# Padding the small products of an mLSTM and attention block to the whole matrix array

**Trace summary.** The page is one execution under the profiler, slowest core; times in us unless marked ns, Lnnn a source line. Parts: engine busy times, 40 slices in busy tenths (PEclk is TensorE's granted clock), DMA queues, the critical chain, the costliest instruction groups (busy, mean ns, idle before and its releaser), DMA issues.

```text
span 990.6 us, 13176 instructions
## 1 busy us (share of the span) xinstructions
PE 983.1 (99%) x4816; PEld 814.8 (82%) x4816; DVE 652.9 (66%) x808; ACT 422.9 (43%) x868; POOL 667.2 (67%) x529
## 2 busy tenths in 40 slices
PE   9999999999999999999999999999999999999998
PEld 7898888878888888888888888888888888888887
DVE  5596345569843696958757485866748577674485
ACT  5542155467622665525243342524334352433440
POOL 0164466626784328978868777877877787887792
PEclk9999999999999999999999999999999999999999
DMA  8634435541321002121121121122112112112213
GB/s 294 211 85 81 110 79 138 138 164 33 108 65 32 22 22 85 54 64 43 43 86 44 43 73 55 43 60 68 43 43 85 43 43 80 48 42 62 78 58 134
DMA packets 103592, 76.87 MB, mean 78 GB/s; under 512 B 30696, under 2 KB 83944, under 8 KB 103528
## 3 DMA queue, kind: packets, MB, share of 16 engines
q1 hardware_dynamic: 102168, 75.00, 25.2%
q10 hardware_dynamic: 1360, 1.02, 0.4%
HBM read 68.15 MB, written 7.36 MB: 76 GB/s over the span
## 4 chain that ended last, share of the span: by engine, by line
PE 90%; DVE 3%; DMA 2%; ACT 1%; SPq 1%; issue 1%; POOL 0%; ACTq 0%; DVEq 0%
PE banks L878 29%; PE banks L880 28%; PE banks L879 28%; DMA x_in<-in_x 1%; PE banks L1065 1%; PE banks L891 1%; PE banks L968 1%; ACT prob L1582 1%; PE banks L1040 1%; PE banks L980 0%; DMA rstd_b<-rstd_rows 0%; PE banks L1027 0%; DMA rstd_rows<-rpadT 0%; PE banks L990 0%; PE banks L953 0%
## 5 line engine op out<-in xcount | busy, mean ns | idle before, releaser
L808 POOL TENSOR_TENSOR wr_lo<-wr_raw,wr_hi 128x512 fp32r<-128x512 f32 x231 | 319.0, 1412 | 27.1 <-ACT wr_hi L1394 21.9
L802 POOL TENSOR_TENSOR wr_raw<-wr_raw,wr_raw 128x512 f32<-128x512 f32 x132 | 193.6, 1471 | 132.3 <-PE banks L880 72.7
L878 PE MATMUL banks<-hf_hi,wr_hi 128*128 128x512 f32 x616 | 240.2, 390 | 0.0
L879 PE MATMUL banks<-hf_lo,wr_hi 128*128 128x512 f32 x616 | 239.8, 389 | 0.0
L880 PE MATMUL banks<-hf_hi,wr_lo 128*128 128x512 f32 x616 | 239.8, 389 | 0.0
L1394 ACT ACTIVATE wr_hi<-wr_raw 128x512 fp32r<-128x512 f32 x231 | 136.6, 625 | 165.0 <-POOL wr_raw L802 106.0
L2246 DVE TENSOR_TENSOR x<-banks,x 128x1024 f32<-128x1024 f32 x138 | 168.8, 1225 | 51.5 <-PE banks L880 35.2
L878 PE MATMUL banks<-w_hi,actT_hi 128*128 128x512 f32 (+1 forms) x384 | 147.1, 383 | 0.9 <-POOL w_lo L739 0.8
L880 PE MATMUL banks<-w_hi,actT_lo 128*128 128x512 f32 (+1 forms) x384 | 143.3, 373 | 0.0
L879 PE MATMUL banks<-w_lo,actT_hi 128*128 128x512 f32 (+1 forms) x384 | 143.0, 372 | 0.0
L878 PEld LDWEIGHTS banks<-hf_hi,wr_hi 128*128 128x128 f32 x616 | 115.7, 188 | 24.4 <-issue 0.4
(11 more groups left out here) (206 smaller groups left out, 1201.5 us busy)
## 6 DMA issues: line engine op xcount, KB each, us to landing
wr_raw<-in_w_up SPq DMA_DIRECT2D x46, 256.0 KB, 3.2
wr_raw<-in_w_gate SPq DMA_DIRECT2D x44, 256.0 KB, 3.4
wr_raw<-in_w_down SPq DMA_DIRECT2D x44, 256.0 KB, 3.1
w_raw<-in_w_in SPq DMA_DIRECT2D x32, 256.0 KB, 3.6
x_in<-in_x SPq DMA_DIRECT2D x4, 1024.0 KB, 13.1
w_raw<-in_w_out SPq DMA_DIRECT2D x16, 256.0 KB, 2.7
x<-in_x SPq DMA_DIRECT2D x8, 512.0 KB, 6.1
out<-x SPq DMA_DIRECT2D x16, 256.0 KB, 2.1
```

Source lines behind the costliest of these rows:

```text
L802: nc.gpsimd.tensor_tensor(wr_raw[slot(q, f)][:, :], wr_raw[slot(q, a)][:, :], wr_raw[slot(q, b)][:, :], ALU.subtract).then_inc(wsum, 1)
L808: nc.gpsimd.tensor_tensor(wr_lo[s][:, :], wr_raw[s][:, :], wr_hi[s][:, :].bitcast(F32), ALU.subtract).then_inc(wf_lo, 1)
L878: nc.tensor.matmul(ps, x_hi, wh, start=first, stop=False, skip_group_check=more)
L879: nc.tensor.matmul(ps, x_hi, wl, start=False, stop=False, skip_group_check=more)
```

**Old kernel.**

- time, median of 3 runs: 992.05 us (991.84 to 992.35)
- the profiled execution: its own time / its span: 992.37 us / 990.6 us
- PE busy: 983.1 us, 99% of the span, 4816 matrix instructions
- DVE busy: 652.9 us, 66%
- ACT busy: 422.9 us, 43%
- POOL busy: 667.2 us, 67%
- chain of waits, by engine: PE 90%, DVE 3%, DMA 2%, ACT 1%, SPq 1%, issue 1%
- granted TensorE clock: 1.00 of full speed in all windows read

**Computes.**

```python
h = rms_norm(x, g_mix)
aq, ak, av, mq, mk, mv, mo, mi, mf = split(h @ w_in)
# attention: 8 query heads, 2 key/value heads of 64, chunks of 64 tokens, window of 2 chunks
att = sliding_window_attention(rms_norm(aq), rms_norm(ak), av, sinks, slopes)
# mLSTM: 4 heads, query/key width 64, value width 128, run over the sequence
mq, mk = silu(causal_dwconv(concat(mq, mk)))
num = inter * (q @ state) + ((q @ k.T) * decay) @ v       # den: the same with a column of ones for v
mh = sigmoid(mo) * num / maximum(abs(den), exp(-m))
state = a_old * state + (k * w).T @ v                     # carried from one piece to the next
x = x + concat(rms_norm(att, g_att), rms_norm(mh, g_ml)) @ w_out
h2 = rms_norm(x, g_ffn)
x = x + (silu(h2 @ w_gate) * (h2 @ w_up)) @ w_down
```

**Modification.** Every product on half of the array is replaced by one on the whole of it, for two heads or two key/value heads at once. Zeros keep the two heads apart.

- mLSTM scores: queries are copied into a tile `qz`, with zeros in the other head's 64 rows.
- mLSTM states: one tile per pair of heads, [128, 2 x 129], with zeros off the diagonal blocks.
- mLSTM updates: full [128, 2 x 129] products per pair, of which the diagonal blocks are read.
- Attention scores: two key tiles, one per key/value head, each with zeros in the other head's rows.
- Attention values: value tiles of 192 columns, with zeros in the middle 64. The two key/value heads accumulate into one region of the result.

DVE makes the padded copies, sets the zeros, and updates the state with four operations on 64 partitions in place of two on 128. The values are moved by six DMAs on SP's queue in place of two on ACT's. The rows of `w_out` and of `g_att` are taken in the new order of heads. Some tiles lie elsewhere, so the wait for the value DMAs also stands ahead of the first eviction of transposed probabilities, and the load of `g_row` comes later.

```diff
 def mlstm_scores(t):
-    for h in range(MH):
-        rows = slice((h % 2) * DK, (h % 2 + 1) * DK)
-        last = nc.tensor.matmul(bank[4 + h % 2][:, (h // 2) * P:(h // 2 + 1) * P],
-                                qkT[rows, 2 + h // 2, a], qkT[rows, h // 2, a], start=True, stop=True)
+    pe.wait_ge(qz_ready, t + 1)
+    for pair in range(MH // 2):
+        last = nc.tensor.matmul(bank[4 + pair][:, 0:2 * P], qkT[:, 2 + pair, a],
+                                qz[:, pair, :, :].rearrange("p i n -> p (i n)"), start=True, stop=True)
...
 def mlstm_states(t):
     for pair in range(MH // 2):
-        for i in range(2):
-            rows = slice(i * DK, (i + 1) * DK)
-            last = nc.tensor.matmul(bank[6 + i][:, value_region(pair)], qi[rows, pair, :],
-                                    cst[rows, pair, :], start=False, stop=pair == 1,
-                                    skip_group_check=True)
+        last = nc.tensor.matmul(bank[6 + pair][:, 0:2 * (DV + 1)], qi[:, pair, :],
+                                cst[pair][:, :], start=False, stop=True,
+                                skip_group_check=True)
...
 def mlstm_updates(t):
-    for h in range(MH):
-        rows = slice((h % 2) * DK, (h % 2 + 1) * DK)
-        last = nc.tensor.matmul(bank[3][rows, (h // 2) * (DV + 1):(h // 2 + 1) * (DV + 1)],
-                                kw[t % 2][:, h, :], mvx[:, t, h, :], start=True, stop=True)
+    for pair in range(MH // 2):
+        heads = slice(2 * pair, 2 * pair + 2)
+        last = nc.tensor.matmul(bank[2 + pair][:, 0:2 * (DV + 1)],
+                                kw[t % 2][:, heads, :].rearrange("p h d -> p (h d)"),
+                                mvx[:, t, heads, :].rearrange("p h d -> p (h d)"), start=True, stop=True)
...
 def att_scores(t):
+    if t == 0:
+        pe.wait_ge(v_zero, 1)
     q = qT[t % 2]
-    for c2 in range(2):
+    for c2, done in ((0, s_c0), (1, s_c1)):
         start = t * P + c2 * CHUNK
         for b in range(2):
-            o = (c2 * 2 + b) * P
-            for kv, done in ((0, s_kv0), (1, s_kv1)):
-                rows = slice(kv * HD, (kv + 1) * HD)
-                last = nc.tensor.matmul(bank[4 + kv][:, o:o + P], q[rows, 2 * b + c2, :],
-                                        kT[rows, start:start + P], start=True, stop=True)
+            o = bank[4 + c2][:, :].rearrange("p (v m n) -> p m v n", v=KV, m=2)[:, b]
+            last = nc.tensor.matmul(o, q[:, 2 * b + c2, :], kTz[:, :, start:start + P],
+                                    start=b == 0, stop=b == 1, skip_group_check=True)
...
 def att_values(t):
+    o = bank[2][:, :].rearrange("p (e c n) -> p c e n", e=4, c=2)
     for c2 in range(2):
         for kv in range(KV):
-            for i2 in range(2):
-                rows = slice(i2 * HD, (i2 + 1) * HD)
-                b0 = kv * 4 + c2 * 2
-                rhs = pT[t % 2][:, b0:b0 + 2, i2 * CHUNK:(i2 + 1) * CHUNK]
-                o = bank[2][rows, kv * 2 * P:(kv + 1) * 2 * P].rearrange("p (b n) -> p b n", b=2)
-                last = nc.tensor.matmul(o[:, :, c2 * CHUNK:(c2 + 1) * CHUNK], v, rhs,
-                                        start=True, stop=True)
+            b0 = kv * 4 + c2 * 2
+            rhs = pT[t % 2][:, b0:b0 + 2, :].rearrange("p b n -> p (b n)")
+            last = nc.tensor.matmul(o[:, c2], vz[c2][:, t, kv * HD:kv * HD + P], rhs,
+                                    start=kv == 0 and c2 == 0, stop=kv == 1 and c2 == 1,
+                                    skip_group_check=True)
...
+def padded_queries(t):
+    if t >= 1:
+        dve.wait_ge(sc_done, t)
+    a = slice(t * P, (t + 1) * P)
+    for i in range(2):
+        rows = slice(i * DK, (i + 1) * DK)
+        ins = V_.tensor_copy(qz[rows, :, i, :], qkT[rows, 0:2, a])
...
     dve.wait_ge(cup_done, tt + 1)
-    step(V_.scalar_tensor_tensor(cst[:, 0, :], cst[:, 0, :], aold2[:, tt, 0:1],
-                                 bank[3][:, 0:DV + 1], ALU.mult, ALU.add))
...
+    for h in range(MH):
+        rows = slice((h % 2) * DK, (h % 2 + 1) * DK)
+        c = value_columns(h % 2)
+        ins = V_.scalar_tensor_tensor(cst[h // 2][rows, c], cst[h // 2][rows, c],
+                                      aold2[rows, tt, h // 2:h // 2 + 1], bank[2 + h // 2][rows, c],
+                                      ALU.mult, ALU.add)
...
+if s == 0:
+    dve.wait_ge(sc_done, T)
+    dve.wait_ge(num_done, T)
+    step(V_.memset(kT1[0:HD, :], 0.0))
+    link(V_.tensor_copy(kT1[HD:P, :], kT0[HD:P, :]))
+    step(V_.memset(kT0[HD:P, :], 0.0))
+    step(V_.memset(v_prev[:, :, HD:2 * HD], 0.0))
+    step(V_.memset(v_cur[:, :, HD:2 * HD], 0.0))
...
+for i in range(KV):
+    v = kvs[:, :, 2 * MH + (KV + i) * HD:2 * MH + (KV + i + 1) * HD]
+    to = slice(2 * i * HD, (2 * i + 1) * HD)
+    sp.dma_start(v_cur[:, :, to], v).then_inc(v_moved, 16)
+    sp.dma_start(v_prev[CHUNK:P, :, to], v[0:CHUNK, :, :]).then_inc(v_moved, 16)
+    sp.dma_start(v_prev[0:CHUNK, 1:T, to], v[CHUNK:P, 0:T - 1, :]).then_inc(v_moved, 16)
```

More of the change, by code:

```diff
@@ L104, in hymba_block @@
     w_out_k = w_out.rearrange("a (k p) n -> k p (a n)", p=P)
+    w_out_h = w_out.rearrange("a (h d) n -> h d (a n)", d=HD)
     w_gate_k = w_gate.rearrange("a (k p) n -> p (a k) n", p=P)
@@ L146, in hymba_block @@
         nm_b = [nm_b0, nm_b1]
+        bias, _ = place("bias", [P, 2, N], at=base[0] - 4 * D)
         stat, _ = place("stat", [P, T])
@@ L161, in hymba_block @@
         aold2, _ = place("aold2", [P, T, 2])
-        den4, _ = place("den4", [P, MH])
         nsink, _ = place("nsink", [P, 8])
@@ L171, in hymba_block @@
         krs, _ = place("krs", [P, 2 * T])
+        den4, _ = place("den4", [P, MH], at=base[0] - 128)
         J = base[0]
@@ L191, in hymba_block @@
         qi, e = place("qi", [P, 2, P], at=e)
-        cst, e = place("cst", [P, 2, DV + 1], at=e)
+        cst0, e = place("cst0", [P, 2 * (DV + 1)], at=e)
         kturn0, _ = place("kturn0", [P, S], at=mwork)
@@ L209, in hymba_block @@
         kvs, e = place("kvs", [P, T, NKV], at=V)
-        v_prev, e = place("v_prev", [P, T, KV * HD], at=e)
-        w1_raw, _ = place("w1_raw", [P, K, NKV], at=V + 4 * T * NKV)
-        kT, v_end = place("kT", [P, CHUNK + S], at=e)
+        pT0, pe_ = place("pT0", [P, 8, P], at=V)
+        pT1, pe_ = place("pT1", [P, 8, P], at=pe_)
+        assert pe_ <= e
+        w1_raw, _ = place("w1_raw", [P, K, NKV], at=e)
+        kTz, v_end = place("kTz", [P, KV, CHUNK + S], at=e)
+        kT0, kT1 = kTz[:, 0, :], kTz[:, 1, :]
+        qz, e = place("qz", [P, 2, 2, P], at=v_end - 4 * (CHUNK + S))
+        cst1, e = place("cst1", [P, 2 * (DV + 1)], at=e)
+        cst = [cst0, cst1]
+        assert e <= v_end
         h2buf0, e = place("h2buf0", [P, D], at=V)
@@ L231, in hymba_block @@
         msq, _ = place("msq", [P, MH * DV], BF16, at=e)
-        bias, e = place("bias", [P, 2, N], at=E)
-        qT0, e = place("qT0", [P, 4, P], at=e)
+        qT0, e = place("qT0", [P, 4, P], at=E)
         qT1, e = place("qT1", [P, 4, P], at=e)
@@ L236, in hymba_block @@
         prob1, e = place("prob1", [P, 8, P], at=e)
-        pT0, e = place("pT0", [P, 8, P], at=e)
         qn, e = place("qn", [P, 4, KV, HD], at=e)
@@ L240, in hymba_block @@
         pq, e = place("pq", [P, N], at=e)
-        pT1, e = place("pT1", [P, 8, P], at=e)
+        v_prev, e = place("v_prev", [P, T, 3 * HD], at=e)
+        v_cur, e = place("v_cur", [P, T, 3 * HD], at=e)
+        vz = [v_prev, v_cur]
         qT, prob, pT = [qT0, qT1], [prob0, prob1], [pT0, pT1]
@@ L349, in hymba_block @@
         d_masked = sem("d_masked")
-        kw_ready = sem("kw_ready")
+        qz_ready = sem("padded_queries_ready")
         scd_ready = sem("scd_ready")
@@ L369, in hymba_block @@
         mixb_ready = sem("mixb_ready")
-        s_kv0 = sem("scores_kv0")
-        s_kv1 = sem("scores_kv1")
+        s_c0 = sem("scores_chunk0")
+        s_c1 = sem("scores_chunk1")
         s_evac = sem("scores_evac")
@@ L381, in hymba_block @@
         pv_done = sem("pv_done")
-        v_zero = sem("v_zero")
+        v_zero = sem("value_and_key_zeros_set")
         v_moved = sem("v_moved")
@@ L427, in slice_source @@
             if g == 1:
-                return [((0, 8), w_in_k[k, :, GATES:GATES + 8]),
-                        ((8, NKV), w_in_k[k, :, AK:AK + 2 * KV * HD])]
+                return [((0, P), (0, 8), w_in_k[k, :, GATES:GATES + 8]),
+                        ((0, P), (8, NKV), w_in_k[k, :, AK:AK + 2 * KV * HD])]
             if g < 5:
                 c = {2: MV, 3: MO, 4: AQ}[g]
-                return [((0, N), w_in_k[k, :, c:c + N])]
-            return [((0, N), w_out_k[k, :, (g - 5) * N:(g - 4) * N])]
+                return [((0, P), (0, N), w_in_k[k, :, c:c + N])]
+            n_ = slice((g - 5) * N, (g - 4) * N)
+            if k < 4:
+                return [((kv * HD, (kv + 1) * HD), (0, N), w_out_h[kv * 4 + k, :, n_]) for kv in range(KV)]
+            return [((0, P), (0, N), w_out_k[k, :, n_])]
         NS = 6 * K
```

(105 more changed lines are left out.)

**Estimate beforehand.** The prediction took PE to bound the kernel, with 18.8 us of longer products on its path and about 1 us possible for zeros. It summed 992 + 19.5 = 1011.5 us, range 1006.5 to 1017.

**Outcome.** Slower: a run takes 1.7% more time than it did.

| | before | after |
|---|---|---|
| time, median | 992.05 us (991.84 to 992.35) | 1008.56 us (1007.65 to 1009.60) |
| ratio to before, 95% interval | | 1.0166 [1.0149, 1.0184] |
| profiled execution: own time / span | 992.37 / 990.6 us | 1008.27 / 1006.5 us |
| PE instructions, busy | 4816, 983.1 us | 4600, 1000.3 us |
| DVE busy | 652.9 us | 666.8 us |

A forecast was written before the change was run, and what follows sets the result against it.

The forecast's parts named there:

- PE bounds it and its small products stand in the open: Whole kernel: PE busy for 99% of the span, so a longer small product moves the end by its whole length.
- The halves overlap already: Half-array products: 68 ns a step against 124 ns for a whole-array product, so the two halves already run side by side.
- The rival: Small products: price by instruction, a pair costs 0.23 us, stages shrink some 5 us, kernel 987 us; chance of faster 0.04.
- the prediction's own group times: Before to after: mLSTM scores, states, updates about 0.55 to 0.89 us; attention scores 1.09 to 1.77, values 1.03 to 1.77.
- the main term: mLSTM and attention small products on PE: doubled columns add 7.5 us and 11.3 us, together 18.8 us.
- Together 18.8 us, all on PE's path: Padded products: 7.5 us from 22 mLSTM groups plus 11.3 us from attention scores and values over 8 tiles.
- the sum: Added PE time of the padded products: 0.55 to 0.89 us per mLSTM group, 1.09 and 1.03 to 1.77 in attention.
- the whole-array row: Profile row of whole-array float32 129-column products: eight take 0.99 us, 124 ns each, read as near 0.95 ns a column.
- DVE's additions fit: mLSTM tiles: two copies and two more state operations fit; DVE's last product ends at 170.87 us, PE needs it at 173.13.
- about 1 us for the zeros: Start of attention: setting the key and value zeros may hold PE for about 1 us.

**Why the prediction was right in direction and total, and what in it was wrong.**

**Outcome and cause.** The change made the kernel 16.5 us slower, 1008.56 against 992.05 us. The main cause is that the padded products stream twice the columns through an array whose halves had already worked side by side. With only the products put back on halves, and every copy, zero, DMA and wait of the change kept, the kernel took 997.1 us: the products cost 11.4 us (the feed-forward layer starts that much later with them). The second cause is the new tile addresses. Moving the changed kernel's tiles by 32 bytes, so that those of the feed-forward layer lie where they lay before, gave 1004.4 us, and moving those of the kernel before by 32 bytes gave 996.1 us: 4.1 us either way. The third is what stands around the products, the copies, zeros and waits. The kernel with the products back on halves is 1.0 us slower than the moved kernel before (997.1 against 996.1 us). The parts are 11.4 + 4.1 + 1.0 = 16.5 us. The third is a remainder, so the sum comes out by itself; the trace has 0.9 us for it, the delay of the feed-forward layer's start against the kernel before once the products are back on halves.

**PE bounds it and its small products stand in the open: right.** PE is busy for 99% of the span before and after. The feed-forward layer starts 12.3 us later than before, and 11.4 of them go with the products.

**The halves overlap already: right.** The prediction read this from steps of 68 ns for a half-array instruction against 124 ns for a whole-array one. With the same instructions reordered so that all of one half come first, the kernel took 999.3 us. The trace of that run shows, in the attention values, each half stepping at about 0.11 us and both running at once. The Trainium skill ("TensorE: Matmul & The Clock Gate", the part on packing small matmuls by row and column tiling) says that products at different tile positions of the array run concurrently. The trace agrees: sixteen half-array instructions took 1.09 us, the eight padded ones that replace them 1.73 us.

**The rival, that a small product's price goes by the instruction and a pair costs 0.23 us: refuted, as the prediction held.** Four instructions of 256 to 258 columns, two pairs of heads, took 0.86 to 0.87 us, 0.43 us a pair. PE lost 216 instructions and gained 17 us of busy time. At 0.23 us a pair the prediction's own group times shrink by 4.2 us, not by some 5.

**The size of the main term: wrong.** The prediction's step was "Together 18.8 us, all on PE's path"; measured were 11.4 us. Three things went into that.

- A half-array group also made its whole-array neighbours longer, which the prediction left out. mLSTM values ahead of such a group took 0.98 us before and 0.89 us after, the one-column product behind the attention values 0.24 and 0.14 us, the query transposes ahead of the attention scores 0.53 and 0.44 us. The mLSTM updates and the projection product behind them grew by 0.18 us (0.93 to 1.11), where the sum has 0.34. So an mLSTM tile grew by 0.73 us and not by the 1.02 us of the sum, an attention tile by 1.15 us and not by 1.42. The first made the mLSTM stage, from its first scores to the first query transposes, 4.8 us longer (70.78 to 75.54 us) in place of 7.5, the second is 8 x 0.27 = 2.2 us.
- The new products were a little cheaper than taken: 0.43 us for a pair in place of 0.445. This is part of the same tile figures. It is 0.84 ns a column, near the lower end of the prediction's 0.83 to 0.95; the whole-array row that it reads these from gives 0.96.
- PE waited 1.6 us once, early in the attention stage before; after the change 0.2 us were left of it. The added work filled that wait.

Together these are 2.7 + 2.2 + 1.4 = 6.3 of the 7.4 us; about 1 us is not placed.

**DVE's additions fit: right.** No new wait of PE for DVE arose in the mLSTM tiles. DVE copies keys and sets the zeros at the start of attention from 200.8 to 205.6 us, which delayed the normalised queries, for which PE waited 0.3 us (0.5 us with the products back on halves). All additions together cost about 1.0 us. The prediction named about 1 us for the zeros, but its sum holds less: 18.8 us and 1 us are 19.8, not the 19.5 that it added.

**What the prediction did not see: the addresses.** It had no term for the 32 bytes by which the feed-forward tiles moved, and they cost 4.1 us. This made up for more than half of what the main term was too large, so that the total of 1011.5 us came close to 1008.6 us partly by chance.

**What stays open.** It is not shown why the feed-forward steps depend on addresses. In three kernels whose feed-forward tiles lie at the old addresses (the kernel before, the same with its half-array products reordered, the changed one moved back) the layer took 625.6 to 625.7 us from the last transposes to the last product. It took 629.4 to 629.6 us in three that lie 32 bytes off (the changed kernel, the same with its products back on halves, the kernel before moved), 628.3 us at 64 bytes, and 630.9 us with only the feed-forward tiles behind the buffers of the normalised hidden state moved by 32 bytes. The cause of these differences stays open.

**What to carry to other kernels.**

Before padding small products to the whole array, read the steps between their starts. Where the two halves already overlap, padding doubles what is streamed, and fewer instructions don't pay for it; what it gave back here is about 0.1 us at a border between half-array and whole-array work, and a wait that the longer work filled. When a layout changes along with the code, compare a part of the kernel that the change doesn't touch: a step that changes there (226.7 to 227.7 ns here) can come from addresses and not from the code, and a pad of a few bytes tests it.

**What the runs showed of the hardware.**

- PE works its halves as two streams with some look-ahead. In the reordered kernel, products of the second column half started at 243.70 us, while four instructions of the first half that stand ahead of them in the program started from 243.69 to 244.02 us. So PE did not start all its products in the order of the program. Runs of four instructions per half cost little (the three mLSTM groups of a tile 1.79 against 1.68 us), runs of eight cost half as much again (attention scores 1.64 against 1.09 us). The same part of the Trainium skill ("TensorE: Matmul & The Clock Gate", packing small matmuls) calls the starts of matmuls strictly in program order. The starts recorded here are not, between the two halves, and the measurement decides.
- Passing from whole-array to half-array products cost about 0.09 us (mLSTM values 0.98 against 0.89 us, query transposes 0.53 against 0.44), passing back 0.10 us at the one-column product (0.24 against 0.14).
- A move of tiles by 32 or 64 bytes, with no instruction changed, made a kernel whose PE is busy for 99% of the span 3.0 to 5.9 us slower, at a granted clock of 1.00.
